# A hybrid decoder block on 8 cores: the last attention projection chunk is loaded over dead probability rows, and a gate chunk over the first feature half of x by token

**Trace summary.** How to read it: one execution, slowest core, us unless ns; L and a number is a source line. 1 busy time by engine, 2 the same in 40 slices (tenths; PEclk the granted TensorE clock), 3 DMA queues, 4 the chain that set the end, 5 groups by cost and what they waited for, 6 DMA issues and landing times.

```text
span 428.5 us, 9348 instructions; the slowest of 8 cores (402.9 to 428.5 us)
## 1 busy us (share of the span) xinstructions
PE 413.7 (97%) x3702; PEld 207.5 (48%) x3702; DVE 194.4 (45%) x377; ACT 137.4 (32%) x214; POOL 19.7 (5%) x63
## 2 busy tenths in 40 slices
PE   7999899999999999998999999999999999999993
PEld 2333253443354555544547466786532465566220
DVE  0072546888933722456685334543264323233203
ACT  4151246665515332874355110322110102101100
POOL 5300100000000000000000000000000000000000
PEclk9998778888888888889999999999998788888887
DMA  8999996699972994597998959978999999999970
GB/s 231 304 332 334 345 334 234 188 329 348 349 286 101 304 336 149 181 312 294 287 309 303 319 182 297 358 236 296 310 331 336 355 341 338 341 338 332 325 290 24
DMA packets 19294, 123.62 MB, mean 288 GB/s; under 512 B 2074, under 2 KB 2586, under 8 KB 4916
## 3 DMA queue, kind: packets, MB, share of 16 engines
q1 hardware_dynamic: 16660, 104.15, 72.5%
q0 software_dynamic: 2592, 18.88, 13.5%
HBM read 122.76 MB, written 0.26 MB: 287 GB/s over the span
## 4 chain that ended last, share of the span: by engine, by line
PE 90%; DVE 4%; ACT 3%; issue 2%; DMA 2%; DVEq 0%; SPq 0%; ACTq 0%
PE ps L1432 21%; PE ps L1632 20%; PE ps L1339 16%; PE ps L1613 7%; PE ps L1482 4%; PE ps L1372 3%; PE ps L1657 3%; PE ps L1364 2%; PE ps L1590 2%; PE ps L1591 2%; PE ps L1592 2%; DMA w_ring<-w_ada 2%; PE ps L1418 1%; DVE th_pair L1076 1%; PE ps L1421 1%
## 5 line engine op out<-in xcount | busy, mean ns | idle before, releaser
L1432 PE MATMUL ps<-h_t,w_ring 128*128 128x512 f32 x160 | 92.7, 723 | 0.3 <-ACT h_t L683 0.2
L951 DVE SCALAR_TENSOR_TENSOR acc<-ada_w,c_pad,acc 128x512 f32<-128x512 f32 x63 | 47.3, 751 | 19.2 <-DMA ada_w<-w_ada 13.6
L1432 PEld LDWEIGHTS ps<-h_t,w_ring 128*128 128x128 f32 x160 | 33.2, 223 | 43.5 <-issue 42.6
L1613 PE MATMUL ps<-p_t,x_nat_sb 128*128 128x264 f32 x128 | 29.0, 388 | 0.0
L1613 PEld LDWEIGHTS ps<-p_t,x_nat_sb 128*128 128x128 f32 x128 | 24.2, 190 | 4.9 <-issue 0.8
L1033 DVE SCALAR_TENSOR_TENSOR xc<-xr,vec_sb,xc 128x511 f32<-128x511 f32 (+2 forms) x30 | 22.5, 750 | 3.2
L1482 PE MATMUL ps<-xc,lru_w 128*128 128x512 f32 x40 | 23.6, 719 | 0.0
L1267 DVE TENSOR_SCALAR cv<-gf,vec_sb 128x64 f32<-128x64 f32 x24 | 5.9, 310 | 37.9 <-ACT gf L872 37.9
L613 POOL DMA_DIRECT2D ada_w<-w_ada x18 | 9.8, 547 | 227.1 <-DVE acc L951 160.7
L710 ACT ACTIVATE xr<-ps 128x512 f32<-128x512 f32 x8 | 4.8, 595 | 42.8 <-PE ps L1432 42.8
L1632 PE MATMUL ps<-w_ring,h 128*32 128x512 f32 x128 | 18.3, 702 | 0.2 <-ACT h L861 0.2
(11 more groups left out here) (277 smaller groups left out, 572.5 us busy)
## 6 DMA issues: line engine op xcount, KB each, us to landing
ada_w<-w_ada POOLq DMA_DIRECT2D x18, 1024.0 KB, 12.0
w_ring<-w_ada SPq DMA_DIRECT2D x14, 1024.0 KB, 15.0
w_ring<-w_uf SPq DMA_DIRECT2D x8, 1024.0 KB, 17.9
w_late<-w_gf SPq DMA_DIRECT2D x6, 1024.0 KB, 14.9
w_ring<-w_gf SPq DMA_DIRECT2D x6, 1024.0 KB, 19.2
w_ring<-w_down SPq DMA_DIRECT2D x6, 1024.0 KB, 26.2
w_late<-w_down SPq DMA_DIRECT2D x6, 1024.0 KB, 30.0
w_ring<-w_xr SPq DMA_DIRECT2D x5, 1024.0 KB, 17.8
```

Source lines behind the costliest of these rows:

```text
L951: ve.scalar_tensor_tensor(a, w[:, j], c_pad[:, k, 0:1], a, ALU.mult, ALU.add).then_inc(ada_part, 1)
L1432: ins = te.matmul(ps[:, bank, :], weight("xr", KD * t + k), h_t[:, k], start=k == 0, stop=k == KD - 1)
L1613: ins = te.matmul(ps[:, bank, 0:HQ], x_nat[:, kb, P * k:P * k + P], p_t[:, kb, HQ * half:HQ * half + HQ], start=kb == 0, stop=kb == NB - 1)
```

**Old kernel.**

| what | value |
|---|---|
| time, median of 3 runs | 434.44 us (433.74 to 436.15) |
| the profiled execution's own time | 430.19 us |
| its span on the slowest core (core 6) | 428.5 us |
| spans of the 8 cores | 402.9 to 428.5 us |
| granted clock of TensorE, core 6 / core 5 | 0.875 / 0.943 |
| TensorE busy over the span | 413.7 us (97%) |
| VectorE / ScalarE busy | 194.4 / 137.4 us |
| DMA, whole span | 123.62 MB, mean 288 GB/s |
| 262 to 297 us (`pv`, `o`) | TensorE busy 34.08 of 35, clock 1.00, DMA share 0.90 |
| 297 to 342 us (`pa`, `out`, second norm) | TensorE busy 43.77 of 45, clock 0.90, DMA share 0.96 |
| 342 to 392 us (FFN) | TensorE busy 50.00 of 50, clock 0.81, DMA share 1.00 |
| 392 to 428 us (`down`, tail) | TensorE busy 29.07 of 36, clock 0.79, DMA share 0.67 |

**Computes.**

```python
h = modulate(rmsnorm(x, g_norm1), shift1, scale1)
xr, gr, q, k, v, fl, mg = jnp.split(h @ w_in, split_idx, axis=-1)
xr = causal_dwconv(xr, w_rnn_conv, b_rnn_conv)
y_rnn = gelu(gr) * rg_lru(xr, w_lru_a, b_lru_a, w_lru_i, b_lru_i, lru_lambda)
y_attn = forgetting_attention(q, k, v, log_sigmoid(fl + b_fgate))
g_r, g_a = jnp.split(sigmoid(mg), 2, axis=-1)
x = x + gate1 * ((g_r * (y_rnn @ w_proj_rnn) + g_a * (y_attn @ w_proj_attn)) @ w_out)
h = modulate(rmsnorm(x, g_norm2), shift2, scale2)
gf, uf = jnp.split(h @ w_ffn_up, 2, axis=-1)
x = x + gate2 * ((gelu(causal_dwconv(gf, w_ffn_conv, b_ffn_conv)) * uf) @ w_ffn_down)
return modulate(rmsnorm(x, g_final), shift_f, scale_f)
```

**Patch.**

- `pa` 3 gets a new place at 0 to 8 KB of each partition, over the probabilities, and waits for the last `p_t` panel. It moves in the list from before `out` 0 to behind `out` 3. So that its place is free of them, `gate2_rows` goes to 8 KB, and the two other row tiles move by 0.25 KB.
- `out` 1 takes the late place that `pa` 3 had.
- x by token is laid out by halves of the features, so that each half is one block of 8 KB. Gate chunk 0 goes over the first half and waits for `pv` 11, the last panel that reads it, where it waited for `pv` 15. Gate chunk 1 takes the place over the transposed probabilities.
- In the list, up chunk 1 comes ahead of gate chunk 0, up 2 ahead of gate 1, and so on.

```diff
-SLOTS = RING + LATE + 5
+SLOTS = RING + LATE + 6
...
-          + [("pr", i) for i in range(5)] + [("v", i) for i in range(4)] + [("pa", i) for i in range(4)]
-          + [("out", i) for i in range(4)]
-          + [key for i in range(2 * NROUND) for key in (("uf", i), ("gf", i))]
+          + [("pr", i) for i in range(5)] + [("v", i) for i in range(4)] + [("pa", i) for i in range(3)]
+          + [("out", i) for i in range(4)] + [("pa", 3)]
+          + [("uf", 0)] + [key for i in range(2 * NROUND - 1) for key in (("uf", i + 1), ("gf", i))] + [("gf", 2 * NROUND - 1)]
           + [("down", i) for i in range(12)])
...
-          ("pa", 3): RING, ("out", 0): RING + LATE + 4, ("gf", 0): RING + 1, ("gf", 1): RING + 2, ("uf", 2): RING + 3,
+          ("pa", 3): RING + LATE + 5, ("out", 0): RING + LATE + 4, ("out", 1): RING, ("gf", 0): RING + 2, ("gf", 1): RING + 1, ("uf", 2): RING + 3,
...
-        x_nat = at("x_nat_sb", 109, [P, NB, D])
+        x_nat = at("x_nat_sb", 109, [P, 2, NB, T])
...
-        gate2_rows, shift_rows, gain_rows = (at(n, 2.25 + 2 * i, [P, T]) for i, n in enumerate(("gate2_rows", "shift_rows", "gain_rows")))
+        gate2_rows, shift_rows, gain_rows = (at(n, kb, [P, T]) for n, kb in (("gate2_rows", 8), ("shift_rows", 4), ("gain_rows", 6)))
...
-        w_ring += [at(f"w_once{n}", kb, [P, CHUNK]) for n, kb in enumerate((16.125, 24.125, 76.25, 84.25, 49))]
+        w_ring += [at(f"w_once{n}", kb, [P, CHUNK]) for n, kb in enumerate((16.125, 24.125, 76.25, 84.25, 49, 0))]
...
-                    elif slot in (RING + 1, RING + 2, RING + 3):
+                    elif slot == RING + LATE + 5:
+                        wait_panel(sp, "p_t", TILE_ORDER[-1])
+                    elif slot == RING + 2:
+                        wait_panel(sp, "pv", KD + KD // 2 - 1)
+                    elif slot in (RING + 1, RING + 3):
                         wait_panel(sp, "pv", 2 * KD - 1)
...
-                        sp.dma_start(x_nat[:, :, T * i:T * i + T], x_nat_in[:, :, T * i:T * i + T]).then_inc(nat_loaded[i], 16)
+                        sp.dma_start(x_nat[:, i], x_nat_in[:, :, T * i:T * i + T]).then_inc(nat_loaded[i], 16)
...
-                    ins = te.matmul(ps[:, bank, 0:HQ], x_nat[:, kb, P * k:P * k + P], p_t[:, kb, HQ * half:HQ * half + HQ],
+                    ins = te.matmul(ps[:, bank, 0:HQ], x_nat[:, k // 4, kb, P * (k % 4):P * (k % 4) + P], p_t[:, kb, HQ * half:HQ * half + HQ],
```

**After the run.** The edit saved 1.3% of the run time.

The kernel after takes 428.27 us (median of 4 runs, 427.49 to 445.75) against 434.35 us (433.74 to 436.15) of the kernel before beside it: ratio 0.9866, 95% interval 0.9823 to 0.9908. It is faster by 1.3%, where no change was forecast.

The account below looks back on a forecast made before the run. The prediction took the kernel as bound by TensorE's work and its granted clock. With 0 removed and 0 added on TensorE's path, it forecast no change, 434.4 us, range 431.5 to 437.0 us.

Parts of the forecast that it names:

- The step that failed: FFN stretch: TensorE busy 50.00 of 50 us at clock 0.81, no load waits there, so the change saves 0.
- The second failed step: Weight queue: last projection chunk keeps over 16 us slack; first gate chunk, 7 us earlier, only lengthens 45 us less landing.
- the forecast of no change: Whole kernel: 0 removed and 0 added on TensorE's path, 434.4 us; chance 0.73 of staying within 0.5%.
- The way to the other side: FFN: hidden wait for an FFN or down chunk; one chunk 7 us earlier gives about 4 us, 430.5 us; chance 0.17.

Follow-up runs that it names:

- the first measurement: The kernel after, with the whole change, against the kernel before beside it: 428.27 us against 434.35 us, ratio 0.9866.

**Why the prediction of no change was wrong.**

**What was measured.** The kernel went from 434.35 to 428.27 us, ratio 0.9866 (0.9823 to 0.9908); 434.4 us was forecast, with 431.5 us as the lower bound.

**The main cause.** In the FFN the kernel's remaining weights keep all 16 DMA engines busy (share 1.00) at about 335 GB/s. Where TensorE has its full clock in the FFN, the kernel before ends with the landing of the last down chunks. Time in which the DMA engines idle earlier is then paid at the end. The kernel before left them idle for about 5 us between 275 and 310 us, because its one queue, which issues in order, stood at a chunk whose place was not yet free. The change opens places earlier and brings the DMA share there from 0.85 to 0.99 on the slowest cores. Shown by: at the full clock over the whole span a core went from 402.6 to 398.5 us (mean of 18 cores each) and, in another comparison, from 404.0 to 399.2 us; with one chunk of 1.05 MB, worth 3.1 us of the DMA engines, loaded a second time in the kernel after, such cores took 2.9 us more (up to about 1 us of it may come from the queue, which that edit also holds up); with half of the up chunks' bytes left out of the kernel before they took 5.2 us less, with TensorE's work unchanged. Cores with the low clock in the FFN gained 0.6 us or less from the earlier bytes and nothing from the missing ones.

**What of the 6.1 us this covers.** Cores at equal clocks gained 4.0 to 4.9 us where the clock was low nowhere. Later runs of the kernel before whose slowest core had the low clock only in the middle took 430.8 to 431.6 us (4 runs; a fifth, 411.96 us, has such a mean clock without the length of that pattern), against 427.5 to 428.3 us for three runs of the kernel after with this pattern in the first measurement: about 3 us. On one chip the same comparison has a single run of the kernel after, 424.97 us against 430.8 to 431.0 us (3 runs). Runs of the kernel before whose slowest core had the low clock in the middle and in the FFN took 431.0 to 434.3 us (6 runs). The 434 us of the first measurement fit the upper end of these; its profiled execution, 430.19 us, had the low clock in both stretches. The clocks of its timed runs are not on record, so the other 3 us remain open: they may come from the clock that the kernel before happened to get. In two further comparisons the ratio was 0.9986 (0.9954 to 1.0017) and 0.9976 (0.9956 to 0.9996): there the slowest core of the kernel after had the low clock in the FFN in 15 of 16 runs. The gain is shown per core, and it reaches the metric only as far as no core with the low clock in the FFN is then the slowest.

**The step that failed.** The prediction said that the change can pay only where TensorE waits for a load, and that by the waits of the profiled core it never does in the FFN. The first half holds. The second failed: the reading was of one core with a granted clock of 0.81 in the FFN. At that clock TensorE needs the 50 us from 342 to 392 us wholly for itself, and the loads just keep up. At the full clock the same work is done sooner and TensorE waits: 6.6 and 7.8 us for down chunks on two cores of the kernel before with the full clock (spans of 402.9 and 404.2 us), and 0 to 3.6 us on four such cores of the kernel after. The profile had the warning in it, a DMA share of 1.00 beside the busy TensorE. Two resources were at their limit at once, and which one sets the end changed with the clock.

**The second failed step.** The slack was judged chunk by chunk: the last projection chunk would be there 16 us early, the first gate chunk long before its first reader. Both were early enough: the chunks went out at 262.23 and 290.96 us, as forecast, and the projection chunk landed about 25 us ahead of its first reader at 310.5 us. But a chunk's own slack says nothing where the queue behind it is full. What counts is the total that has been moved by a given time. On two cores with the full clock that is 2.1 MB more by 342 us (109.17 against 107.09 MB), 6 us at 333 GB/s, and their spans differ by 6.6 us (402.9 and 396.3 us). On the slowest cores of the first measurement it is 1.15 MB more.

**What held.** No instruction of an engine was added or taken away; the forecast of no change holds, to 0.6 us, for cores with the low clock in the FFN (-0.6 and -0.5 us). The way to the other side, that a wait for a down chunk hides outside the profiled execution and is worth about 4 us, named the right wait, and was given a chance of only 0.17. Its size met the 4.0 to 4.9 us per core by luck: it was put on one chunk fetched 7 us earlier, and the gate chunk fetched so much earlier, with nothing else changed, took 0.2 us off.

**Parts.** The projection chunk's move alone and the gate chunk's move alone took 0.7 and 0.2 us off cores with the full clock, too little to tell from nothing, and left the DMA share between 245 and 275 us at 0.87 to 0.92 and 0.86 to 0.94, where it was 0.88 to 0.91 before. The whole change gives 0.98 to 1.00. Without the new order of up and gate chunks the change gave 2.9 us instead of 4.0 us, a difference whose interval reaches down to nothing. The queue issues in order, and in the trace of either half it stands at the next chunk whose place is not free, which undoes what the first chunk gained.

**What to carry to other kernels.**

Where the DMA share is 1.00 in the last stage, add up the idle time of the DMA engines ahead of it: it says about how much earlier loads can give (here 5 us, of which 4 to 5 us came back on cores with the full clock), even if no engine waits for a load in the profiled core. Look at such a core's granted clock before concluding from its waits; ask what would end last if the clock were the other one, and open the row of a core that had it. With one in-order queue, free all the places that stand in its way, as one alone may give nothing. And compare cores at equal clocks, as the time of the slowest core alone hid a gain of 4 us in two of three comparisons.

**What the runs showed of the hardware.**

**The clock falls by pairs of cores.** A granted clock of 0.81 for about 150 us in the middle of the span costs about 23 us (404.0 to 427.3 us for two means of the kernel before on one chip); low in the middle and in the FFN, cores reach 433 us. One execution of the kernel before had three of the patterns at once:

```profile
core 0: 405.0 us, clock 0.948
...
core 4: 402.9 us, clock 0.989
core 5: 404.2 us, clock 0.990
core 6: 429.1 us, clock 0.923
core 7: 424.4 us, clock 0.922
```

The Trainium skill, in "TensorE: Matmul & The Clock Gate", section "Seeing it yourself", names a peak-current limiter that takes the whole die to 13/16 of the clock, 81.2%. The trace agrees with the value, 0.81. It does not agree with "the whole die": here cores 4 and 5 kept mean clocks of 0.989 and 0.990 beside 0.923 and 0.922 of cores 6 and 7 of the same die.

**At full clock and full DMA, TensorE pauses where no wait is shown.** Besides the waits for weights there are gaps in the middle of a chunk's matmuls, where nothing is waited for in the profile. From the kernel after, slowest core:

```profile
357.21 0.80 PE L1343 MATMUL ps<-h,w_ring 128*64 128x66 f32 x18 [0.81 <-issue]
...
365.14 1.92 PE L1343 MATMUL ps<-h,w_ring 128*64 128x66 f32 x58 [0.43 <-issue]
366.98 1.92 PE L1636 MATMUL ps<-w_late,h 128*32 128x512 f32 x16
368.84 1.79 PE L1343 MATMUL ps<-h,w_ring 128*64 128x66 f32 x53
372.00 0.57 PE L1343 MATMUL ps<-h,w_ring 128*64 128x66 f32 x11 [1.37 <-issue]
```

Between the last two gaps lie 58 + 16 + 53 = 127 matmuls, with their weight loads 254 instructions. The page before lists an instruction queue with 30 packets and 0.49 MB, 16 KB each. The Trainium skill, in "Runtime: NRT & Kernel Launch", section "Instruction fetch mechanics", says that instructions come in blocks of 16 KiB, 256 of them, through a DMA queue, and that this is hidden as a rule. Spacing and packet size agree. If the gaps are this fetching, it is not hidden here, where the data queues fill the engines: 7.1 us in 6 gaps on this core, 6.7 us on a core of the kernel before with the full clock, against 0.3 us on the profiled core with the low clock in the FFN. That a late block is the cause is argued from the spacing and was not tried.
